# A hybrid encoder layer on eight cores: one program instead of two, the mLSTM state work inside the value projection, and another order of the first block products

**Profile.** The page is one execution under the profiler, slowest core; times in us unless marked ns, Lnnn a source line. Parts: engine busy times, 40 slices in busy tenths (PEclk is TensorE's granted clock), DMA queues, the critical chain, the costliest instruction groups (busy, mean ns, idle before and its releaser), DMA issues. The chain is left out here.

```text
span 1031.9 us, 12104 instructions; the slowest of 8 cores (1023.7 to 1031.9 us)
## 1 busy us (share of the span) xinstructions
PE 983.4 (95%) x4517; PEld 802.9 (78%) x4517; DVE 696.1 (67%) x870; ACT 448.8 (43%) x682; POOL 382.2 (37%) x203
## 2 busy tenths in 40 slices
PE   5989999999999999999999999999999998899895
PEld 4867888888888888887788888887777877667674
DVE  5797867766867867656778767742888526568543
ACT  6744334234244243243343334641437423586554
POOL 0246636636735645315544134100100006016453
PEclk9999999999999999999999999999999999999899
DMA  8304332332332332299963335003326208999990
GB/s 244 82 1 153 112 94 102 112 102 92 113 102 92 113 102 92 94 301 308 317 170 109 92 92 152 1 1 102 87 82 173 13 1 179 310 290 281 301 279 22
DMA packets 100652, 141.03 MB, mean 137 GB/s; under 512 B 20497, under 2 KB 68818, under 8 KB 99186
## 3 DMA queue, kind: packets, MB, share of 16 engines
q1 hardware_dynamic: 91378, 122.79, 39.6%
q10 hardware_dynamic: 9024, 17.30, 5.5%
q0 software_dynamic: 192, 0.16, 0.1%
HBM read 119.43 MB, written 20.81 MB: 136 GB/s over the span
## 5 line engine op out<-in xcount | busy, mean ns | idle before, releaser
L89 PE MATMUL bank<-b_hi,a_w_hi 128*128 128x512 f32 x560 | 218.7, 391 | 5.5 <-ACT gate_acc L409 3.9
L91 PE MATMUL bank<-b_hi,a_w_lo 128*128 128x512 f32 x560 | 218.3, 390 | 0.0
L90 PE MATMUL bank<-b_lo,a_w_hi 128*128 128x512 f32 x560 | 218.3, 390 | 0.0
L89 PEld LDWEIGHTS bank<-b_hi,a_w_hi 128*128 128x128 f32 x560 | 105.5, 188 | 28.2 <-issue 6.3
L89 PE MATMUL bank<-down_hi,act_hi 128*128 128x512 f32 x308 | 120.3, 391 | 2.6 <-DVE down_lo L825 2.2
L91 PEld LDWEIGHTS bank<-b_hi,a_w_lo 128*128 128x128 f32 x560 | 105.4, 188 | 22.0
L90 PEld LDWEIGHTS bank<-b_lo,a_w_hi 128*128 128x128 f32 x560 | 105.6, 189 | 21.7
L91 PE MATMUL bank<-down_hi,act_lo 128*128 128x512 f32 x308 | 120.0, 390 | 0.0
L90 PE MATMUL bank<-down_lo,act_hi 128*128 128x512 f32 x308 | 119.9, 389 | 0.0
L800 POOL TENSOR_TENSOR down_sum<-down,down 128x1024 f32<-128x1024 f32 (+1 forms) x30 | 74.4, 2480 | 107.9 <-DVE down_lo L825 96.2
L346 POOL TENSOR_TENSOR a_w_sum<-raw_up 128x512 f32<-128x512 f32 x50 | 68.8, 1381 | 114.3 <-PE bank L91 80.5
(11 more groups left out here) (298 smaller groups left out, 1913.9 us busy)
## 6 DMA issues: line engine op xcount, KB each, us to landing
raw_act<-act_scratch ACTq DMA_DIRECT2D x30, 512.0 KB, 5.4
act_scratch<-act_sums SPq DMA_DIRECT2D x11, 1280.0 KB, 4.7
proj_raw<-w_in SPq DMA_DIRECT2D x48, 256.0 KB, 5.2
raw_up<-w_up SPq DMA_DIRECT2D x11, 1024.0 KB, 7.5
f_raw<-w_gate SPq DMA_DIRECT2D x11, 1024.0 KB, 13.0
f_raw<-w_up SPq DMA_DIRECT2D x11, 1024.0 KB, 16.9
f_down<-w_down SPq DMA_DIRECT2D x11, 1024.0 KB, 12.8
raw_gate<-w_gate SPq DMA_DIRECT2D x10, 1024.0 KB, 5.5
```

What stands on the lines that cost most here:

```text
L89: pe.matmul(out, w_hi, r_hi, start=first, stop=False)
L90: pe.matmul(out, w_hi, r_lo, start=False, stop=False)
L91: return pe.matmul(out, w_lo, r_hi, start=False, stop=last)
```

**Old kernel.**

- time, median of 3 runs (lowest to highest): 1109.19 us (1037.66 to 1161.1)
- the profiled execution: its own time: 1033.65 us
- its span, slowest core (all cores): 1031.9 us (1023.7 to 1031.9)
- granted TensorE clock, all cores: 0.991 to 0.996
- PE, DVE, ACT, POOL busy: 95%, 67%, 43%, 37%
- DMA queue q1: 122.79 MB: 39.6% of 16 engines' span

**Reference program.**

```python
x = x + 0.5 * swiglu(rmsnorm(x, norm_ffn1), w1_gate, w1_up, w1_down)
h = rmsnorm(x, norm_mix)
c_ml, v_ml, o_ml, g_ml, q_na, k_na, v_na = split(h @ w_in)
# mLSTM group, 4 heads x 128: centred 5-tap conv + SiLU -> q, k; gates; a matrix memory
# scanned forward and backward, both summed, RMS-normed, times sigmoid(o)
y_ml = mlstm_mixer(c_ml, v_ml, o_ml, g_ml + b_gates, conv_w, conv_b, w_q_ml, w_k_ml, gn_ml)
# neighbourhood attention, 8 heads x 64, an 8x16 clamped window on a 16 x 64 grid, learned bias
y_na = na_mixer(q_na, k_na, v_na, gq_na, gk_na, rpb)
x = x + concatenate([y_ml, y_na]) @ w_out
x = x + 0.5 * swiglu(rmsnorm(x, norm_ffn2), w2_gate, w2_up, w2_down)
x = rmsnorm(x, norm_final)
```

**Modification.** There is one program. The semaphores of the first half are cleared by one instruction of GpSimd and used again, with no barrier. The `V_ML` tiles are made in another order (chunk 4 first, chunk 0 last). The keys of a chunk are weighted once, with the sum of the forward and the backward weight, the state of that chunk is one product for each head, between or inside the `V_ML` tiles, and VectorE adds it, times a side of 0 or 1, to the state of each direction. The transposed attention keys and queries, the own scores and the first two steps of the attention loop move there too. The bias, the first weights of layer 2 and `w_out` are loaded during the `V_ML` tiles, into other places; a fourth buffer is there for gate and up weights, and layer 2's later loads are issued in another order. `w_out` is multiplied within the attention loop except for the last two pairs. In layer 1, before the block products, ScalarE and VectorE split weights and operands in another order, with the second SiLU and its product earlier.

```diff
-    def clear_semaphores(self):
-
-        self.nc.clear_and_free_semaphores(self.semaphores)
-        self.nc.all_engine_barrier()
-        self.semaphores = []
+    def recycle(self):
+
+        self.spent = list(self.semaphores)
+        numbers = [s.num for s in self.spent]
+        assert numbers == list(range(numbers[0], numbers[-1] + 1))
+        return range(numbers[0], numbers[-1] + 1)
...
-        for ns in (A_SUMS[:SPLIT], A_SUMS[SPLIT:]):
-            weight_sums(FIRST, ns)
-            weight_sums(FIRST + 1, ns)
+        weight_sums(FIRST, A_SUMS[:SPLIT])
+        weight_sums(FIRST + 1, A_SUMS[:SPLIT])
+        weight_sums(FIRST, A_SUMS[SPLIT:])
+        pool.wait_ge(b_ready, 2 * len(LOW_ORDER))
+        weight_sums(FIRST + 1, A_SUMS[SPLIT:])
...
         high_pieces(3, 2)
+        silu_direct(1)
+        high_weights(act, FIRST, 3)
         act.wait_ge(b_summed, 10)
-        high_pieces(5, 4)
-        high_pieces(6, 6)
-        silu_direct(1)
-        for n in range(3, NPROD):
-            high_weights(act, FIRST, n)
         act.wait_ge(direct_done, 4)
         high_pieces(4, 8)
+        high_weights(act, FIRST, 4)
+        for n in (5, 6):
+            high_pieces(n, 4 + 2 * (n - 5))
+            high_weights(act, FIRST, n)
...
-        for n in (3, 5, 6):
+        low_pieces(3)
+        multiply_direct(1)
+        low_weights(dve, FIRST, 3)
+        for n in (4, 5, 6):
             low_pieces(n)
-        for n in range(3, NPROD):
             low_weights(dve, FIRST, n)
-        multiply_direct(1)
-        low_pieces(4)
...
+V_ORDER = (4, 5, 6, 7, 3, 2, 1, 0)
...
         pool.wait_ge(lo_ready, HALVES * KD)
+        pool.wait_ge(gates_loaded, 16)
+        pool.sem_clear(spent).then_inc(recycled, 1)
...
+                if s == V_ML and kd == KD // 2:
+                    sh.mixers.tensor_within(pe, n - first_v)
...
+            if s == V_ML:
+                sh.mixers.tensor_beside(pe, n - first_v)
...
+        sp.wait_ge(sh.recycled, 1)
+        prefetch.load_down(sp, 0)
+        sp.wait_ge(sh.u_ready, MLH)
         sp.dma_start(gn[:].rearrange("p h e -> p (h e)"), gn_dram.rearrange("o h e -> (o h e)").partition_broadcast(P))\
           .then_inc(gn_loaded, 16)
         prefetch.ffn_gain(sp)
-        prefetch.mix_weights(sp)
-
+        width = 2 * GRID_W - 1
+
+        sp.wait_ge(sh.tile_done, sh.first_v + 3)
+        for h in range(NAH):
+
+            sp.dma_start(bias[heads[h % 2], h // 2],
+                         bass.AP(tensor=rpb_dram.tensor, offset=h * ROWS * SLOTS * width,
+                                 ap=[[1, GRID_W], [width, ROWS * SLOTS], [1, GRID_W]])).then_inc(bias_loaded[h // 2], 16)
+        sp.wait_ge(keys_done, NC - 1)
+        prefetch.load(sp, 0)
+
+        for rows in reversed(range(4)):
+            sp.wait_ge(sh.tile_done, sh.first_v + V_ORDER.index(rows) + 1)
+            prefetch.mix_weights(sp, rows)
         sp.wait_ge(sums_done, DIRS)
-        sp.wait_ge(bias_ready, PAIRS)
-        prefetch.weights(sp)
+        for c in range(1, 3):
+            prefetch.load(sp, c)
...
+    def take_state(dve, j):
+
+        dve.wait_ge(local_done, j + 1)
+        if j:
+            dve.wait_ge(state_added, TAKEN * j)
+        for d in range(DIRS):
+            side = sh.sides[:, d, KEY_ORDER[j]:KEY_ORDER[j] + 1]
+            for half in range(2):
+                part = state[:, d, 2 * half:2 * half + 2]
+                found = banks[6 + half][:, 0:2 * (MLD + 1)].rearrange("p (h e) -> p h e", h=2)
+                if j == 0:
+                    dve.tensor_scalar(part, found, side, None, ALU.mult).then_inc(state_added, 1)
+                else:
+                    dve.scalar_tensor_tensor(out=part, in0=found, scalar=side, in1=part, op0=ALU.mult, op1=ALU.add)\
+                       .then_inc(state_added, 1)
+
+    def weigh_keys(dve, j):
+
+        c = KEY_ORDER[j]
+        dve.wait_ge(keys_done, j + 1)
+        weights = key_cols[:].rearrange("p (h c) -> p h c", h=MLH)[:, :, c]
+        dve.tensor_tensor(keys[:, c - 1], key_bank(j)[:].rearrange("p (h e) -> p h e", h=MLH),
+                          weights.unsqueeze(2).to_broadcast([P, MLH, MLD]), ALU.mult).then_inc(keys_ready, 1)
...
+    def vector_third(dve):
+        for pair in range(2, PAIRS):
+            dve.wait_ge(k_turned, pair + 1)
+            dve.tensor_scalar(na_k_t[:, pair, 0:BANK], banks[pair][:], sh.gain_k[:], None, ALU.mult).then_inc(k_vector, 1)
+        take_state(dve, 4)
         dve.wait_ge(masked, 2)
+        dve.wait_ge(sh.m_loaded, 16 * DIRS * MLH)
         for d in range(DIRS):
             dve.tensor_tensor(weight[:, d], m_all[:, d], mask[:, d].unsqueeze(1).to_broadcast([P, MLH, P]), ALU.add)\
                .then_inc(arg_ready, 1)
+        maxima(dve, 0)
+        dve.wait_ge(q_read, 1)
         for d in range(DIRS):
             dve.wait_ge(carry_ready, d + 1)
-            dve.tensor_tensor(q_scaled[:, d], sh.q_t[:], carry[:, d], ALU.mult).then_inc(scaled_ready, 1)
+            dve.tensor_tensor(carry[:, d], q_t[:], carry[:, d], ALU.mult).then_inc(scaled_ready, 1)
+        take_state(dve, 5)
+        maxima(dve, 1)
+        normalise(dve, 0)
+        take_state(dve, 6)
...
+    def local_state(pe, j):
+
+        c = KEY_ORDER[j]
+        pe.wait_ge(keys_ready, j + 1)
+        sh.wait_read(pe, sh.first_v + V_ORDER.index(c))
+        if j == 0:
+            pe.wait_ge(units.cols_ready, 4)
+            pe.wait_ge(units.ones_ready, 3)
+        else:
+            pe.wait_ge(state_added, TAKEN * j)
+        for h in range(MLH):
+            last = pe.matmul(local(h), keys[:, c - 1, h], sh.v[:, c, h], start=True, stop=True)
+        last.then_inc(local_done, 1)
...
+    def tensor_within(pe, i):
+        if i == 3:
+            local_state(pe, 1)
+        if i == 4:
+            local_state(pe, 3)
+        if i == 5:
+            turn_keys(pe, 0)
+            turn_keys(pe, 1)
+        if i == 6:
+            scores(pe, 0)
+        if i == 7:
+            local_state(pe, 6)
+
+    def tensor_beside(pe, i):
+        if i == 0:
+            own_queries_and_keys(pe)
+        if i == 1:
+            other_keys(pe, 0)
+            other_keys(pe, 1)
+        if i == 2:
+            local_state(pe, 0)
+            other_keys(pe, 2)
+            other_keys(pe, 3)
+        if i == 3:
+            local_state(pe, 2)
+            other_keys(pe, 4)
+            other_keys(pe, 5)
+        if i == 4:
+            other_keys(pe, 6)
+            turn_rest(pe)
+        if i == 5:
+            turn_keys(pe, 2)
+            turn_keys(pe, 3)
+            local_state(pe, 4)
+        if i == 6:
+            local_state(pe, 5)
+            own_scores(pe)
+            scores(pe, 1)
+
+    def mix_rows(pe, half, rows, first, last_row):
+        for k in rows:
+            source = y_ml_t[:, k] if k < MLH else y_na[:, k - MLH]
+            last = pe.matmul(mix_bank[half][:], source, prefetch.mix[:, k, half * BANK:(half + 1) * BANK],
+                             start=(k == first), stop=(k == last_row))
+        return last
...
-        states(0)
-        scores(0)
+        scores(pe, 2)
         sums(0)
-        scores(1)
-        states(1)
+        sums(1)
         turn(0)
-        sums(1)
-        scores(2)
-        turn(1)
         for n in range(STEPS):
-            if n and n + AHEAD < STEPS:
-                scores(n + AHEAD)
-            if n and n + 1 < STEPS:
+            if n + AHEAD < STEPS:
+                scores(pe, n + AHEAD)
+            if n + 1 < STEPS:
                 turn(n + 1)
+            if n == 3:
+                pe.wait_ge(y_ready, MLH)
+                for h in range(MLH):
+                    last = pe.transpose(y_bank[:, h * P:(h + 1) * P], y_ml[:, h], ident[:])
+                last.then_inc(y_turned, 1)
+            if n == 5:
+                pe.wait_ge(y_read, 1)
+                pe.wait_ge(prefetch.mix_loaded[0], 32)
+                mix_rows(pe, 0, range(MLH), 0, KD - 1)
+            if n == 6:
+                pe.wait_ge(n_max, 2 * (STEPS - 1))
+                mix_rows(pe, 1, range(MLH), 0, KD - 1)
+            if n == 7:
+                pe.wait_ge(n_read, 2)
+                pe.wait_ge(prefetch.mix_loaded[1], 32)
+                for half in range(HALVES):
+                    mix_rows(pe, half, range(MLH, MLH + 2), 0, KD - 1)
...
+    SLOT = (0, 1, 2, 0, 3, 1, 2, 0, 3, 1, 2)
...
+        load_weights(sp, 3)
+        sp.wait_ge(mixed, HALVES)
+        weights.load_down(sp, 1)
+        weights.load(sp, 4)
+        weights.load_down(sp, 2)
+        for c in range(5, COUNT):
+            load_weights(sp, c)
+            load_down(sp, c - 2)
+        load_down(sp, COUNT - 2)
+        load_down(sp, COUNT - 1)
...
-    run(nc, first, second)
-    mem.clear_semaphores()
...
+    run(nc, (first, second, mixers, last))
```

More of the change, by code:

```diff
@@ L98, in __init__, with run @@
         self.sync, self.gpsimd, self.scalar, self.vector, self.tensor = sync, gpsimd, scalar, vector, tensor
-def run(nc, first, second):
+def run(nc, phases):
```

(202 more changed lines are left out.)

495 lines of the change are left out of this document (190 added, 305 removed).

**Effect.** Run time went down by 1.3%.

The kernel after takes 1023.46 us, median of 4 runs (1022.72 to 1025.3). Against the kernel before the ratio is 0.9871 (95% interval 0.9852 to 0.989): faster by 1.3%, clear of the noise and within 2%. The profiled executions went from 1033.65 to 1022.72 us, their spans from 1031.9 to 1020.9 us.

A forecast was written before the change was run, and what follows sets the result against it. From 850 us the kernel was taken to alternate between TensorE and the DMA loads. Gains of 18 us (mixer stretch), 4 us (layer 2) and 2 us (gate_acc wait) took 1033.65 us to about 1010; predicted 1011 us, range 997 to 1028.

The forecast's parts named there:

- 18 us from the stretch between the `V_ML` tiles and layer 2: Between value tiles and layer 2: barrier, bias and the mixer stretch's stalls, with the saved products, give 18 us.
- 4 us from layer 2: Layer 2, where TensorE idles 11 of 107 us: 4 us gained, since later loads still wait.
- 2 us from layer 1: First block products of layer 1: of TensorE's 3.9 us wait for gate_acc, 2 us are gained.
- The lengthening of the value tiles: `V_ML` tiles: half the state products, own scores and two attention steps move in and lengthen them, about 9 us.
- The stall of TensorE on VectorE's state additions: Inside the `V_ML` tiles: in-order TensorE might stall on VectorE's state additions; part of the 1024 us case.
- The 6 us estimated for saved products: Separate forward and backward state products become one set, saving an estimated 6 us of TensorE.
- barrier, bias and stalls: Mixer stretch: these with the saved products give 18 us; bias load and addition, 4.9 and 2.9 us, leave the chain.
- the waits of the later loads: Layer 2: later loads still wait for the sums, for y and for buffers, limiting its gain to 4 us.
- its way to the other side: Loads issued behind the attention loop set the end, TensorE stalls in tiles; only barrier and bias gained, 1024 us.

**Why the change brought half of what was predicted.**

The prediction was right on the side (faster) but forecast 1011 us, a gain of 2.2% on the profiled 1033.65 us, and gave 0.70 to more than 2%; measured were 1023.46 us and a ratio of 0.9871, 1.3%. Its sum had three terms: 18 us from the stretch between the `V_ML` tiles and layer 2, 4 us from layer 2, 2 us from layer 1.

**Main cause of the shortfall: the later loads of layer 2.** Layer 2 was to take 4 us less and took 5.1 us more, because most of its weights are issued only behind the mixers while the layer itself starts 16 us earlier. With 3 MB of them issued earlier and nothing left out, the same kernel took 9.3 us less (median span of the four cores of a die 1008.95 for 1018.25 us), of which 7.2 us lie in layer 2 in the profiles.

In the two profiles the first product of layer 2 starts at 916.73 and at 900.62 us, 16.1 us earlier, and the spans end 11.0 us earlier, so 5.1 us were given back in layer 2. In the medians of all eight cores it is 16.0 us earlier and 3.8 us given back.

**Main cause of the gain: the stretch between the last value tile and the attention loop.** Before, the last `V_ML` tile ended at 849.4 us (851.77 less the wait of 2.41) and the first transpose of the loop came at 869.19 us: 19.8 us. After, it is 857.77 - 853.05 = 4.7 us. The trace of before divides the 15.1 us: TensorE waits 2.4 us at the barrier, the own scores take 1.0 us and the state products of the two directions 6.3 us each, one behind the other with no further gap; 0.8 us come back, as other products stand there now. A good part of this only moved into the value tiles (next paragraph). Behind the loop the rest of `w_out` and the turning of x shrink by another 6 us or so (904.14 to 916.73 before, 893.9 to 900.6 after: 12.6 and 6.7 us). This account is read from the two traces; no run took a single part of it out.

**The lengthening of the value tiles was foreseen in size.** The prediction had 9 us for state products, own scores and two attention steps moved in. The two trace positions of the first own-query products (805.67 us after two tiles, 794.65 us after one) and a tile of 5.44 us put the start of the tiles at 794.8 and 789.2 us; they last 54.6 us before and 63.9 us after, 9.3 us more. The stall of TensorE on VectorE's state additions, which the prediction feared, did not come: the only wait that the trace lists for TensorE in these tiles is one of 1.0 us for a low part of the tile weights.

**First step that failed: the stretch of tiles and mixer was given 18 us net.** Measured: 67.4 us from the last tile to layer 2 before, 47.6 us after, so 19.8 us, less the 9.3 us of longer tiles: 10.5 us. The 6 us estimated for saved products are about right (10.5 us less the 4.0 us of idle time below). The other 12 us were for barrier, bias and stalls, but TensorE was idle for only 11.4 us in this stretch before (55.97 busy of 67.37) and is still idle for 7.4 us after (40.15 of 47.57): 4.0 us went. The sum added the bias (4.9 us of load, 2.9 us of addition) to the rest as if it stood alone. It did not: the bias loads and is added from 852.43 to 860.4 us, and TensorE works on state products, scores and output products through all of that time but the first 0.3 us, up to the first transpose. The attention loop keeps its length: from its first transpose to its last values 869.19 to 904.14 us, 35.0 us, before, and 857.77 to 893.9 us, 36.1 us, after, now with three quarters of the `w_out` products in it instead of one quarter.

**Second step that failed: the loads.** The prediction said that with about 10 MB moved ahead the loads should hardly hold back layer 2, and gave it 4 of the 11 us that TensorE was idle there. It named the waits of the later loads, but let them only shrink the gain; it did not compare the bytes still to come with the time that layer 2 needs. In the kernel after, from 895 us on, eight chunks of gate and up, ten down blocks and the final gain are still to come, 26.5 MB by their sizes (27.8 million bytes), 93 us at the 299 GB/s of the 920 to 980 us stretch; they run until 988 us, at a DMA share of 0.98. In the 24 us ahead of that the share is 0.13, because chunk 3 waits for y and down block 1 for the end of the `w_out` product. Layer 2 alone needs 109.5 us: with the later loads cut to an eighth it took 109.4 to 109.8 us on every core of a die in either kernel. With the loads whole it takes 114.6 us before and 118.4 us after (medians of eight cores). So the loads cost 5 us before and 9 us after; the earlier start of layer 2 has outrun them. With two kinds of loads moved into the pause (3 MB, nothing left out) layer 2 fell to 110.4 us.

The prediction named late loads, together with stalls in the tiles, as its way to the other side, with 1024 us, and gave it too little weight. That its 1024 us are nearly the measured time is in part luck: the loads came as it said, the stalls in the tiles did not, and more than barrier and bias was gained.

The Trainium skill, "DMA: Bandwidth & Descriptors", section Specifications, gives about 358 GB/s as the HBM limit of one core; the 299 GB/s of the 60 us from 920 us on, at a DMA share of 0.98, lie below it, so the measured rate is the one to reckon with.

**Third, the term for layer 1 was too small.** The prediction took 2 us, without a reason for the half, from the wait of 3.9 us for the gate accumulator, and left out one of 1.6 us for the up accumulator that stood in the same list. Both vanished, 5.5 us, and with this order alone in the kernel before the die span fell from 1036.2 to 1030.0 us. That this difference is 6.2 and not 5.5 us is within the spread. Nothing downstream took it back.

The terms measured: layer 1 -5.5, tiles +9.3, behind the tiles -19.8, layer 2 +5.1 us, together -10.9 us, which is the difference of the profiled executions (1033.65 to 1022.72 us). Against the forecast layer 2 is 9.1 us worse, the stretch of tiles and mixer 7.5 us worse and layer 1 3.5 us better. What stays open: what the bias would cost if it still came late in the new order, where no state products stand beside its load; no such kernel was run.

**What to carry to other kernels.**

When work in front of a stage that streams weights gets shorter, ask for that stage: bytes still to come at its start, over the measured rate, against its own work; and look for pauses in the transfers ahead of it. Here 10 MB moved early did not keep layer 2 from getting longer, and 3 MB more, put into such a pause, brought 9.3 us. Costs that stand in the chain of waits at the same time as work that is also removed count once: check what TensorE does meanwhile. Read the whole list of waits at a place that a reordering touches, not the largest alone.

**What the runs showed of the hardware.**

The low parts of weights on VectorE (`f_w_lo`, two inputs of 128x2048 float32 from SBUF) take 2.28 us alone and up to 6.4 us while GpSimd computes `f_d_lo`, an operation of the same kind, and that one takes 4.5 to 6.4 us. From the kernel with moved loads, GpSimd and then VectorE (start us, us):

```profile
931.26 6.42 POOL L2239 TENSOR_TENSOR f_d_lo<-f_down,f_d_hi 128x2048 fp32r<-128x2048 f32 x1 [5.34 <-ACT f_d_hi L2251]
939.70 4.63 POOL L2239 TENSOR_TENSOR f_d_lo<-f_down,f_d_hi 128x2048 fp32r<-128x2048 f32 x1 [2.02 <-ACT f_d_hi L2251]
```

```profile
930.92 2.28 DVE L2174 TENSOR_TENSOR f_w_lo<-f_raw,f_w_hi 128x2048 fp32r<-128x2048 f32 x1
940.09 6.39 DVE L2174 TENSOR_TENSOR f_w_lo<-f_raw,f_w_hi 128x2048 fp32r<-128x2048 f32 x1
946.80 2.28 DVE L2174 TENSOR_TENSOR f_w_lo<-f_raw,f_w_hi 128x2048 fp32r<-128x2048 f32 x1
```

In these rows the operation that starts first keeps its time, and the other loses nearly the whole overlap. At 939.70 us GpSimd is first: both run together for 4.2 us, and VectorE takes 4.1 us longer than alone. At 930.92 us VectorE is first and takes its 2.28 us; GpSimd, together with it for 1.9 us, takes 1.8 us longer than in its 4.63 us row.

The Trainium skill, "GPSIMD Engine Reference", section 1. Specifications, says that GpSimd shares its SBUF interfaces with VectorE and contends with its instructions that have two SBUF inputs; the trace agrees. With the later loads cut to an eighth VectorE is busy 58.6 of 60 us in the middle of layer 2 in the kernel before and 54.3 us in the kernel after, but layer 2 is equally long in both. TensorE is busy 56.9 of 60 us in both, so the loads are the first limit of layer 2, and engine work lies 5 to 9 us behind it.
